# Exponentials ahead of the PSUM copy in the attention steps of a decoder kernel

### Which function is being tuned?

```
s = einsum('nbqgrd,nbkgd->nbgrqk', qb, kb) * (hd ** -0.5)
valid = (dist >= 0) & (dist <= n_steps) & (kabs >= 0)
s = where(valid, s, NEG_INF); m = s.max(-1)
pexp = exp(s - m[..., None]); l = pexp.sum(-1)
o = einsum('nbgrqk,nbkgd->nbqgrd', pexp, vb)
```

### What was edited?

On ScalarE, in each step of a tile, the exponentials `exps(k)` are issued ahead of the copy `turned_out(k - 2)` (or `turned_out(steps - 2 + k)` of the tile before) instead of behind it.

```
                     for k in range(steps):
+                        exps(k)
                         if k >= 2:
                             turned_out(k - 2, nk)
                         elif before:
                             turned_out(steps - 2 + k, before[1])
-                        exps(k)
                         if k == 4 and before and heads == H_C:
                             outputs_high(before[0])
                         if k and after:
                             stage(after[0], k - 1)
```

### What does the profiler show before the change?

The page is one execution under the profiler, slowest core; times in us unless marked ns, Lnnn a source line. Parts: engine busy times, 40 slices in busy tenths (PEclk is TensorE's granted clock), DMA queues, the critical chain, the costliest instruction groups (busy, mean ns, idle before and its releaser), DMA issues.

```text
span 3535.5 us, 50546 instructions
## 1 busy us (share of the span) xinstructions
PE 3276.4 (93%) x21025; PEld 3143.0 (89%) x21025; DVE 1396.7 (40%) x1851; ACT 917.0 (26%) x1877; POOL 785.8 (22%) x226
## 2 busy tenths in 40 slices
PE   5999999984699999999999899896989999999998
PEld 4998988973588899999999799885979999999988
DVE  7615022044554533333334561473263333333364
ACT  3107044071143311010111530592150111101151
POOL 2320220300012233233223223100213323323321
PEclk9999999987799999999999999997999999999999
DMA  2321320359721222222224121001212121122411
GB/s 106 122 73 45 119 95 29 125 168 319 251 93 39 89 98 85 98 98 87 96 86 161 39 89 51 31 0 40 83 77 83 70 82 65 55 82 82 165 39 64
DMA packets 84291, 325.26 MB, mean 92 GB/s; under 512 B 19057, under 2 KB 32177, under 8 KB 66097
## 3 DMA queue, kind: packets, MB, share of 16 engines
q1 hardware_dynamic: 84160, 323.41, 25.9%
HBM read 274.21 MB, written 107.46 MB: 108 GB/s over the span
## 4 chain that ended last, share of the span: by engine, by line
PE 82%; DVE 7%; ACT 5%; issue 3%; DMA 2%; SPq 1%; ACTq 0%; DVEq 0%
PE psum L787 62%; PE psum L812 6%; PE psum L859 3%; PE psum L725 2%; PE psum L884 2%; PE psum L759 1%; PE psum L870 1%; ACT pr L1315 1%; DVE xa L1738 1%; ACT q_st L1300 1%; DVE rs L1685 1%; DVE xa L1746 1%; PE psum L986 1%; PE psum L1068 1%; PE psum L1063 1%
## 5 line engine op out<-in xcount | busy, mean ns | idle before, releaser
L656 POOL CAST w_hi<-w_raw 128x2184 fp32r<-128x2184 f32 x109 | 226.1, 2075 | 2671.8 <-PE psum L787 2006.2
L787 PE MATMUL psum<-h_hi,w_hi 128*128 128x364 f32 x2832 | 627.6, 330 | 12.4 <-DVE tmp L2242 6.8
L787 PE MATMUL psum<-h_lo,w_hi 128*128 128x364 f32 x2544 | 564.4, 330 | 5.9 <-DVE h_hi L1715 5.9
L658 POOL TENSOR_TENSOR w_lo<-w_raw,w_hi 128x2184 fp32r<-128x2184 f32 x109 | 545.6, 5005 | 8.7
L787 PE MATMUL psum<-h_hi,w_lo 128*128 128x364 f32 x2304 | 509.6, 329 | 0.0
L787 PEld LDWEIGHTS psum<-h_hi,w_hi 128*128 128x128 f32 x2832 | 495.4, 189 | 13.4 <-DVE tmp L2242 7.4
L2258 DVE TENSOR_TENSOR xa<-xa,psum 128x1092 f32<-128x1092 f32 x256 | 330.8, 1292 | 380.9 <-PE psum L787 380.5
L787 PEld LDWEIGHTS psum<-h_lo,w_hi 128*128 128x128 f32 x2544 | 442.2, 189 | 6.5 <-DVE h_hi L1715 6.2
L787 PEld LDWEIGHTS psum<-h_hi,w_lo 128*128 128x128 f32 x2304 | 400.7, 189 | 0.0
L1597 ACT ACTIVATE tmp<-tmp 128x1092 f32<-128x1092 f32 x64 | 71.6, 1118 | 1259.7 <-DVE tmp L2242 1259.7
L787 PE MATMUL psum<-hid_hi,w_hi 128*128 128x364 f32 x1536 | 338.1, 328 | 3.5 <-DVE xa L2258 3.5
(11 more groups left out here) (317 smaller groups left out, 4346.5 us busy)
## 6 DMA issues: line engine op xcount, KB each, us to landing
w_raw<-in_wall SPq DMA_DIRECT2D x111, 1092.0 KB, 5.0
kt_sb<-in_kt SPq DMA_DIRECT2D x16, 1024.0 KB, 12.2
out_ovs<-in_v SPq DMA_DIRECT2D x8, 2032.0 KB, 15.4
x_keep<-xa SPq DMA_DIRECT2D x2, 4368.0 KB, 11.8
xd_late<-x_keep SPq DMA_DIRECT2D x2, 4368.0 KB, 14.1
out_oks<-in_kt SPq DMA_DIRECT2D x8, 1008.0 KB, 8.2
out_ovs<-in_v SPq DMA_DIRECT2D x8, 1008.0 KB, 8.9
og<-o_st SPq DMA_DIRECT2D x24, 264.0 KB, 2.0
```

Of the source, the lines that this page charges most:

```text
L656: pool.tensor_copy(high[:, :], w_raw[:, :]).then_inc(hi_made, 1)
L658: pool.tensor_tensor(low[:, :], w_raw[:, :], high[:, :].bitcast(F32), ALU.subtract).then_inc(split, 1)
L787: mm = pe.matmul(UNIT[s][:, c, :], w[:, kc, cols], x[:, kc, c * CH:(c + 1) * CH], start=first, stop=last)
```

### How long did it take before?

| What | Value |
|---|---|
| Median of three runs | 3543.31 us |
| Profiled execution | 3537.33 us |
| Its span, first to last instruction | 3535.5 us |
| TensorE matmul (PE) busy | 3276.4 us, 93% |
| TensorE weight load (PEld) busy | 3143.0 us, 89% |
| VectorE (DVE) busy | 1396.7 us, 40% |
| ScalarE (ACT) busy | 917.0 us, 26% |
| GpSimd (POOL) busy | 785.8 us, 22% |
| Mean granted TensorE clock | 0.966 of full speed |

### What happened to the run time?

The kernel now needs 1.6% more time.

The kernel with the change takes 3603.78 us (median of four runs, 3599.87 to 3604.84). The kernel before, on the same chip, takes 3544.76 us (four runs, 3537.33 to 3555.69). The ratio is 1.0164, with a 95% interval of 1.0148 to 1.018: 59 us slower, where the forecast said 55.4 us and a time of 3598.7 us. The profiled execution took 3605.07 us, its span is 3603.3 us.

A forecast was written before the change was run, and what follows sets the result against it. ScalarE and TensorE were both nearly full, so order decides waiting; the exchange closes a ring. 8 x (1.67 + 1.17 + 0.67 + 3.41) = 55.4 us on the median 3543.31 gives 3598.7 us, range 3578 to 3618.

The forecast's parts named there:

- The ring: Attention loop: exponentials, copy, weighing, scores, mask, maximum close a loop every two steps, 5.16 us, 5.35 in the layer.
- W waits for C: On TensorE, weighing the values waits for ScalarE's copy of turned probabilities from PSUM to SBUF; copy to weighing 0.65 us.
- The layer, 27.3 us: Sliding-window layer: segment by segment, +3.41 us a tile, from 20.42 to 23.83 us, over eight tiles.
- Group 0, 13.4 us: Dilated group 0: two rounds of the ring, 10.57 us a tile against 8.90, so +1.67 over eight tiles.
- Groups 1 and 2, 9.4 and 5.4 us: Dilated groups 1 and 2: +1.17 us a tile, the middle of two bounds, and +0.67 (8.85 against 8.18).
- Eight tiles: Each attention stage: first and last tiles counted as whole, giving 55.4 us; seven, the lower bound, giving 48.4.
- TensorE idles some 50 us more: Sign on TensorE: some 50 us more idleness, most before the weighing (L884) and released by the copy (L1323).
- The rival of the clock: Groups 0, 1 and layer: TensorE's pauses lower its clock, 40 us more at most, 20 likelier, giving 3619; chance 0.11.
- Time outside the four stages, said to be unchanged: Sign outside the three dilated groups and the sliding-window layer: the time there stays unchanged.
- Faster: Rival at 28 tile borders: exponentials start 0.62 us earlier, winning 17 us, 3526; chance 0.03.
- no change: Rival on ScalarE: the exchange costs nothing if the copy is never waited for; chance 0.04.
- group 2 hidden: Rival behind group 2: cached-key transfers hide its loss, up to 5.4 us, giving 3593; chance 0.04.

The follow-up runs named there:

- The two parts tried alone: The exchange in the sliding-window layer's step 0 alone, or in its steps 1 to 7 alone, on the kernel before: 3563.31 us and 3560.05 us.
- dilated_only: The exchange made in the three dilated groups alone, the sliding-window layer keeping the order of the kernel before: 3573.2 us, ratio 1.0094.
- unrolled: The changed kernel with the tile loops of group 0 and the sliding-window layer written out: 3603.9 us, ratio 1.0163 to the kernel before.
- layer_border: The kernel before with the exchange only in step 0 of the sliding-window layer's tiles: 3563.31 us, ratio 1.0053.
- before: The kernel without the change, in the old order on ScalarE: 3544.76 us.
- layer_border_fed: The kernel before with the exchange only in the layer's step 0, plus 16 unread TensorE transposes at each border: 3558.24 us, ratio 1.0035.

### Why was the prediction right, and where it missed?

- **The ring.** Right, and shown: W waits for C (13.5 to 51.6 us), the exchange costs the stages 11.6 us and not 61.5 when the weighing is put off, and work in the ring counts in full. A round without register instructions took 5.39 and 5.20 us (5.41 and 5.16 said), and in the layer 5.33 (5.35).
- **The layer, 27.3 us.** Measured 26.56. No segment is off by more than 0.14 us. That the totals lie so close is in part luck: one tile with the lower clock brought 1.49 us that the sum leaves out, and without it the layer would be at 25.1. The tile is 3.26 us longer and not 3.41, and the end of the stage 2.35. The two parts tried alone did not give their terms: 3.32 for 1.68 and 2.43 for 1.73. The sum holds for the two in a row, since the ring brings TensorE to the border later and its wait there is 1.52 us, not 2.58.
- **Group 0, 13.4 us.** The term that was mis-sized most: 18.06 measured. Register instructions had been priced ahead of E alone, by ScalarE's 0.17; they lie in the hand-overs of TensorE and VectorE as well and cost 2.7 us over the tiles. And 2.25 us came from the clock in the last tile.
- **Groups 1 and 2, 9.4 and 5.4 us.** Measured 10.19 and 6.71. The middle of two bounds was good for group 1 (tiles of 10.69 and 10.87, so 2.44 us a pair for 2.34). In group 2 the six tiles after take 8.51 to 9.45, mean 8.84, where 8.85 was said; before they are not all 8.18 as the one read, but 7.49 to 8.53, mean 8.04. The longest had the lower clock all through, which the sum leaves out:

```profile
808.47:817.92 9.45, 9.10 (x41) 8.35 (x40) 4.31 (x13) 7.22 (x27) 0.00 (x0) 0.50 0.46 140
```

  `dilated_only` and `unrolled` have one such tile each, of 9.64 and 9.66 us at 0.51; tiles of the new order at 0.88 to 0.93 take 8.50 to 9.04. Without the tile of 9.45 the mean is 8.72 and the difference 0.68, next to the 0.67 of the sum; with it 0.80. Single tiles vary by more than that, so group 2 bears the term out only roughly.
- **Eight tiles.** The choice of eight instead of seven was right: the first and last tiles were longer too (in the layer by 3.22 and 2.35 us).
- **TensorE idles some 50 us more.** It idles 38.2 us more in the four stages. The other 23.3 us are busy time. Part of that is the clock: group 2 had 0.85 granted and now 0.74, group 0 0.98 and now 0.95. A tile of the layer with the clock at 1.00 also has 0.6 us more of busy time (19.80 for 19.18), so another part is not the clock; it may lie in how the ends of waiting matmuls are modelled. How it divides stays open.
- **The rival of the clock.** Its size, 20 us, did not come, but it was not absent: one tile of the layer took 25.17 us and not 23.68, the last of group 0 2.25 us more, and one of group 2 some 0.7 us more than the others. With the register instructions' 2.7 us these make 7.1 us, where the stages grew by 6.1 more than the sum; without them the sum would have been about 1 us too high. The granted clock of the layer fell from 0.98 to 0.96, not clearly below, as the forecast had it. In the layer, TensorE's timeline and then the window over that tile:

```profile
2432.25 1.10 PE L884 MATMUL psum<-vc_sb,pt 128*128 x8 [1.52 <-ACT pt L1323]
2433.19 1.94 PE L859 MATMUL psum<-kc_sb,qc_st 128*128 x4
```

```profile
2432.00:2457.20 25.20, 21.47 (x136) 18.72 (x136) 14.98 (x29) 18.31 (x59) 0.00 (x0) 0.93 0.00 0
```

  The pause before it is the 1.52 us that the other tiles have as well, without a fall. In `layer_border` one of the pauses of 2.58 us was without a fall too, and at the end of group 0 the clock fell behind pauses of 0.57 and 0.58 us. Which pause a fall follows isn't told by its length.
- **Time outside the four stages, said to be unchanged.** In the profiled pair it grew by 6.3 us (67.8 in the span less 61.5 in the stages). Between groups 1 and 2 it is 149.23 us in both. Between groups 0 and 1 it is 151.19 instead of 149.23, which starts with the clock still low. Between group 2 and the layer it is 1466.44 instead of 1460.68; but kernels whose groups 0 to 2 are as before have 1462.35, 1464.82, 1466.86 and 1475.03 there. The stretch varies by itself, and the change isn't shown to touch it.
- **Faster, no change, group 2 hidden.** None came. The waits in the ring answer the first two, group 2's stage is longer by 6.71 us, and nothing behind it was shorter.

### What carries over to other kernels?

Before an instruction is moved on an engine that runs in order, follow what it releases round to the next thing that it or its neighbour waits for: a copy that comes behind the exponentials of a later step joins their loop, and then every hand-over in it counts, however idle the engines are. Such a ring is added from start-to-start distances of a few adjoining rows, and checked by one edit that opens it and one that lengthens it. If an engine that others wait for has work that can come later, move that work behind what they wait for; here it gave 5 us where the exchange lost 59.

### What did the runs show of the hardware?

TensorE's pauses of 2.4 to 2.8 us at the borders in `layer_border` were followed by the lower level of the clock (0.50 granted, scores of up to 2.02 us instead of 1.08) at six borders of seven; in the one shown, 0.50 was granted from about 2344.6 to 2348. Pauses of 1.45 to 1.90 us at the borders of the changed kernel were followed by it once in seven, pauses of 1.45 us in `unrolled` twice, the 0.75 and 0.83 us of the layer's other borders (`before`, `layer_border_fed`) never; but at the end of group 0 it followed 0.57 and 0.58 us. Sixteen transposes of 1.91 us together, put into the longest pause, kept the clock at 1.00 and made the stage of the profiled execution 8.5 us shorter although they were additional work. Register instructions of a rolled loop cost nothing in group 0 before (72.12 us written out, 72.20 rolled), about 0.2 us a tile in the layer before, where TensorE waits at each border (20.24 against 20.42), and about 0.6 us a tile in the ring of group 0 (10.59 against 11.17).
